# The order of ScalarE's copies, evictions and exponentials in the last attention stage, and where gate panels end

### What is the reference?

```python
proj = h @ b_w_in[i]
q, gate, q_mem, g_mem = jnp.split(proj, [BR_W, 2 * BR_W, 2 * BR_W + MEM_W], axis=-1)
y_br = diff_attention(q, k_sh, v_sh, ...)
y_mem = memory_cross_attention(q_mem, mem_n, w_mem_kv[l])
y = jnp.concatenate([y_br * silu(gate), y_mem * silu(g_mem)], axis=-1) @ w_out[l]
x = x + rms_norm_2(y, post_norm[l])

# diff_attention, for a block of 128 queries
s = jnp.einsum('bqhcd,bkhcd->bhcqk', q_blk, k)          # c: two score maps for each head
s = jnp.where(allowed, s + bias[None, :, None], -jnp.inf)
p = jax.nn.softmax(s, axis=-1)
attn = p[:, :, 0] - lam * p[:, :, 1]
o = jnp.einsum('bhqk,bkhe->bqhe', attn, v)              # then rms_norm_2 over e

# memory_cross_attention
s = jnp.einsum('bshd,bmhd->bhsm', q, k) * (HEAD_DIM ** -0.5)
o = jnp.einsum('bhsm,bmhd->bshd', jax.nn.softmax(s, axis=-1), v)
```

### Which lines change?

In the differential steps and in the steps of the second memory attention ScalarE now does three things in another order: first the copy of the transposes of u - 3, then the eviction of a gate panel that ends in this step, then the exponentials of u, and last, as before, the copy of the value product. The earlier memory attention keeps its order. The memory steps take 3, 3, 3, 3 and 4 gate pieces in turn in place of 3 each, so that the third panel ends with the last piece of memory step 4 (it ended with the first piece of step 5) and the fourth with the last piece of step 9 (it ended in step 10). TensorE's and VectorE's programs are otherwise the same.

```diff
--- before.py
+++ after.py
@@ -522,12 +522,12 @@
         GATE_PANELS = [3, 4, 5, 7]
         PIECES = [(i, m) for i in GATE_PANELS for m in range(2 * KC)]
         PLAN, at = [], 0
-        for what, steps, n in (("diff", ND + LAG + 1, 2), ("memory", 2 * MW // HD + LAG + 1, 3)):
+        for what, steps, counts in (("diff", ND + LAG + 1, [2]), ("memory", 2 * MW // HD + LAG + 1, [3, 3, 3, 3, 4])):
             for u in range(steps):
-                pieces = PIECES[at:at + n]
+                n = counts[u % len(counts)]
+                PLAN.append((what, u, PIECES[at:at + n]))
                 at += n
-                PLAN.append((what, u, pieces))
-        PLAN[-1][2].extend(PIECES[at:])
+        assert at >= len(PIECES)
 
         def head(u):
 
@@ -2719,24 +2719,33 @@
                     act(hid[:, c, :], ps[:, 0:T], ACT.Silu).then_inc(*s.signals("silu_ready"))
                     extra(c)
 
-            def attend(at, steps=None):
+            def attend(at, steps=None, panels=()):
+
+                def exponential(u):
+                    eng.wait_ge(done("max_" + at.name), u + 1)
+                    if u >= SLOTS:
+                        eng.wait_ge(*filled_at(("pt", at.name, u - SLOTS)))
+                    key = ("s", at.name, u)
+                    act(at.pslots[:, u % SLOTS, 0:at.keys(u)], bank_of(key)[:, 0:at.keys(u)], ACT.Exp,
+                        bias=at.soft[:, 0, u:u + 1], accum_out=at.soft[:, 1, u:u + 1]).then_inc(*s.empties(key))
+
+                def keep_transposed(w):
+                    eng.wait_ge(*filled_at(("pt", at.name, w)))
+                    ps = bank_of(("pt", at.name, w))
+                    if w >= 4:
+                        eng.wait_ge(*filled_at(("o", at.name, w - 4)))
+                    act(at.tslots[:, w % 4, 0:at.keys(w)], ps[:, 0:at.keys(w)], ACT.Copy)\
+                        .then_inc(*s.empties(("pt", at.name, w)))
 
                 for u in steps or range(at.n + LAG):
+                    if at.name == "memory1" and LAG <= u < at.n + LAG:
+                        keep_transposed(u - LAG)
+                    for i in panels:
+                        take_panel(i)
                     if u < at.n:
-                        eng.wait_ge(done("max_" + at.name), u + 1)
-                        if u >= SLOTS:
-                            eng.wait_ge(*filled_at(("pt", at.name, u - SLOTS)))
-                        key = ("s", at.name, u)
-                        act(at.pslots[:, u % SLOTS, 0:at.keys(u)], bank_of(key)[:, 0:at.keys(u)], ACT.Exp,
-                            bias=at.soft[:, 0, u:u + 1], accum_out=at.soft[:, 1, u:u + 1]).then_inc(*s.empties(key))
-                    if LAG <= u < at.n + LAG:
-                        w = u - LAG
-                        eng.wait_ge(*filled_at(("pt", at.name, w)))
-                        ps = bank_of(("pt", at.name, w))
-                        if w >= 4:
-                            eng.wait_ge(*filled_at(("o", at.name, w - 4)))
-                        act(at.tslots[:, w % 4, 0:at.keys(w)], ps[:, 0:at.keys(w)], ACT.Copy)\
-                            .then_inc(*s.empties(("pt", at.name, w)))
+                        exponential(u)
+                    if at.name == "memory0" and LAG <= u < at.n + LAG:
+                        keep_transposed(u - LAG)
 
 
             root_columns(("ms", 1))
@@ -2999,14 +3008,8 @@
             eng.wait_ge(*filled_at("lam2"))
             ps = bank_of("lam2")
             act(columns2[:, 34:36], ps[:, 0:2], ACT.Exp).then_inc(*s.empties("lam2"))
-            def diff_steps(steps):
+            def diff_steps(steps, panels):
                 for u in steps:
-                    if u < ND:
-                        eng.wait_ge(done("max_diff"), u + 1)
-                        for c in range(2):
-                            x = both[:, u % SLOTS, c, 0:P * (u % 2 + 1)]
-                            act(x, x, ACT.Exp, bias=soft2[:, c, u:u + 1], accum_out=sums2[:, c, u:u + 1])\
-                                .then_inc(*s.signals("exp_diff"))
                     if LAG <= u < ND + LAG:
                         w = u - LAG
                         eng.wait_ge(*filled_at(("dpt", w)))
@@ -3015,6 +3018,14 @@
                             eng.wait_ge(*filled_at(("do", w - 4)))
                         n = P * (w % 2 + 1)
                         act(tslots2[:, w % 4, 0:n], ps[:, 0:n], ACT.Copy).then_inc(*s.empties(("dpt", w)))
+                    for i in panels:
+                        take_panel(i)
+                    if u < ND:
+                        eng.wait_ge(done("max_diff"), u + 1)
+                        for c in range(2):
+                            x = both[:, u % SLOTS, c, 0:P * (u % 2 + 1)]
+                            act(x, x, ACT.Exp, bias=soft2[:, c, u:u + 1], accum_out=sums2[:, c, u:u + 1])\
+                                .then_inc(*s.signals("exp_diff"))
                     if u > LAG:
                         w = u - LAG - 1
                         eng.wait_ge(*filled_at(("do", w)))
@@ -3023,13 +3034,11 @@
                             .then_inc(*s.empties(("do", w)))
 
             for what, u, pieces in PLAN:
+                panels = [i for i, m in pieces if m == 2 * KC - 1]
                 if what == "diff":
-                    diff_steps([u])
+                    diff_steps([u], panels)
                 else:
-                    attend(memory(1), [u])
-                for i, m in pieces:
-                    if m == 2 * KC - 1:
-                        take_panel(i)
+                    attend(memory(1), [u], panels)
             eng.wait_ge(*emptied_at(("do", ND - 1)))
             for i in range(3):
                 two = slice(2 * i, 2 * i + 2)
```

### Where does the old version spend its time?

How to read it: one execution, slowest core, us unless ns; L and a number is a source line. 1 busy time by engine, 2 the same in 40 slices (tenths; PEclk the granted TensorE clock), 3 DMA queues, 4 the chain that set the end, 5 groups by cost and what they waited for, 6 DMA issues and landing times.

```text
span 1181.8 us, 19450 instructions
## 1 busy us (share of the span) xinstructions
PE 1138.8 (96%) x8463; PEld 953.0 (81%) x8463; DVE 481.6 (41%) x972; ACT 287.3 (24%) x684; POOL 53.8 (5%) x70
## 2 busy tenths in 40 slices
PE   6978999999999999999999999999999999999997
PEld 4747888888887857688888888888899788886676
DVE  8995544434225338531000000427464542505431
ACT  5612500000004255421000000233121321203442
POOL 3110011011000000000000000000013000000000
PEclk8999999999999999999999999999999999999999
DMA  9894799998733452354444341544420004552220
GB/s 297 328 343 149 249 349 350 365 353 318 292 107 115 134 169 74 122 164 149 136 165 156 124 161 36 172 143 141 126 74 5 3 2 142 182 164 82 72 72 36
DMA packets 122019, 195.64 MB, mean 166 GB/s; under 512 B 5796, under 2 KB 104782, under 8 KB 115534
## 3 DMA queue, kind: packets, MB, share of 16 engines
q1 hardware_dynamic: 110778, 131.15, 34.5%
q0 software_dynamic: 9360, 59.77, 12.9%
q10 hardware_dynamic: 1796, 3.47, 0.9%
HBM read 191.50 MB, written 1.05 MB: 163 GB/s over the span
## 4 chain that ended last, share of the span: by engine, by line
PE 87%; DVE 7%; ACT 3%; issue 1%; DMA 1%; SPq 1%; ACTq 0%; DVEq 0%
PE psum L655 65%; PE psum L1025 12%; ACT arena L2512 2%; DVE arena L1696 2%; PE psum L929 1%; PE psum L1495 1%; DVE sq L1696 1%; ACT sq L2512 1%; DVE xT L1702 1%; PE psum L1470 1%; DMA arena<-in_s_c_im 1%; DVE arena L1962 1%; PE psum L1260 1%; DVE arena L1702 1%; PE psum L1605 1%
## 5 line engine op out<-in xcount | busy, mean ns | idle before, releaser
L655 PE MATMUL psum<-hT,ring 128*128 128x256 f32 x1392 | 310.4, 380 | 1.9 <-ACT arena L2512 1.1
L655 PEld LDWEIGHTS psum<-hT,ring 128*128 128x128 f32 x1392 | 262.1, 190 | 41.1 <-issue 6.5
L2512 ACT ACTIVATE arena<-psum 128x256 f32<-128x256 f32 (+6 forms) x215 | 96.8, 475 | 635.1 <-PE psum L655 582.7
L655 PE MATMUL psum<-hT,arena 128*128 128x256 f32 (+1 forms) x960 | 162.8, 338 | 0.3 <-DVE hT L1696 0.2
L655 PEld LDWEIGHTS psum<-hT,arena 128*128 128x128 f32 (+1 forms) x960 | 141.3, 176 | 19.4 <-issue 1.3
L1696 DVE TENSOR_TENSOR arena<-arena,psum 128x256 f32<-128x256 f32 (+1 forms) x75 | 39.2, 536 | 265.8 <-ACT arena L2512 236.5
L655 PE MATMUL psum<-arena 64*64 64x64 f32 (+7 forms) x1868 | 105.7, 244 | 0.9 <-ACT arena L2512 0.5
L655 PEld LDWEIGHTS psum<-arena 64*64 64x64 f32 (+3 forms) x1868 | 84.8, 141 | 15.0 <-issue 10.9
L1025 PE MATMUL psum<-arena,ring 128*128 128x256 f32 x384 | 85.0, 380 | 0.0
L1025 PEld LDWEIGHTS psum<-arena,ring 128*128 128x128 f32 x384 | 72.6, 190 | 11.0 <-issue 1.2
L655 PE MATMUL psum<-ring,arena 128*128 128x256 f32 (+2 forms) x288 | 73.2, 415 | 0.5 <-ACT arena L2512 0.5
(11 more groups left out here) (258 smaller groups left out, 1157.0 us busy)
## 6 DMA issues: line engine op xcount, KB each, us to landing
aring<-in_ada_w POOLq DMA_DIRECT2D x36, 1024.0 KB, 8.0
ring<-in_a_w_in SPq DMA_DIRECT2D x14, 1024.0 KB, 5.4
arena<-in_ffn_w_gate SPq DMA_DIRECT2D x12, 1024.0 KB, 8.2
arena<-in_ffn_w_up SPq DMA_DIRECT2D x12, 1024.0 KB, 8.0
ring<-in_ffn_w_down SPq DMA_DIRECT2D x12, 1024.0 KB, 5.3
ring<-in_ffn_w_gate SPq DMA_DIRECT2D x10, 1024.0 KB, 9.3
ring<-in_ffn_w_up SPq DMA_DIRECT2D x10, 1024.0 KB, 7.2
arena<-in_ffn_w_down SPq DMA_DIRECT2D x10, 1024.0 KB, 5.1
```

Source lines behind the costliest of these rows:

```text
L655: return eng.matmul(dst, w, x, start=first, stop=last)
L2512: return eng.activation(dst, x, f, **k)
```

### What were the times without the change?

| what | before |
|---|---|
| time, median of 3 runs | 1184.34 us (1180.72 to 1187.31) |
| time of the profiled execution | 1183.66 us |
| its span in the trace | 1181.8 us |
| TensorE busy (PE) | 1138.8 us, 96% of the span |
| VectorE busy (DVE) | 481.6 us, 41% |
| ScalarE busy (ACT) | 287.3 us, 24% |
| the last attention stage | from 1074 to 1139 us of the span |

### Faster or slower?

The kernel needs nearly the same time, 0.39% less.

| | before | after |
|---|---|---|
| time, median of 20 runs | 1183.25 us | 1178.57 us |
| time of the profiled execution | 1183.66 us | 1178.55 us |
| its span | 1181.8 us | 1176.7 us |

The ratio of the times is 0.9961 with a 95% interval of 0.9950 to 0.9971, so the change takes 3.4 to 5.9 us off, about 4.7 us, and lies within half a per cent, as forecast.

A forecast was written before the change was run, and what follows sets the result against it. A loop through VectorE, ScalarE and TensorE bounds the differential part, TensorE the memory part. Terms -3.1 - 0.9 - 0.7 + 0.3 = -4.4 us take 1184.3 to 1179.9 us, range 1176.2 to 1183.8 us.

The forecast's parts named there:

- The loop through ScalarE's copy: Differential steps, last attention stage: copy behind two exponentials delays TensorE's scores; VectorE idles 3.21 us, of which 3.1 counted as gain.
- That the copy alone frees VectorE: Differential steps: putting the copy ahead of the exponentials cuts the loop, so nearly all of 3.21 us idle should go.
- cost of 0.3 us: Panel steps: exponentials now wait for the panel's last gate piece and its eviction, counted as about 0.3 us lost.
- The drain: Behind the last scores: TensorE's 1.22 us wait for the copy goes; 0.9 us counted, since the last probabilities bind next.
- The memory part: Memory steps: TensorE, the limit, waits 0.78 us for the panel ending in mid-step; ending at a step's end gains 0.7.
- The strongest rival of the forecast: Four panel steps each lose an exponential pair, 1.09 us, starving VectorE, and the loop closes again: 1188.7 us; slower 0.04.

### Why the total was forecast well, though part of the reason was wrong

The main cause of the gain is that VectorE no longer waits in the differential steps of the last attention stage: from its first operation to its last long score-plus-bias pair it took 21.89 us in place of 25.45, the starts of its long steps (256 keys) 4.15 us apart in place of 4.97 to 5.40. TensorE's granted clock was 1.00 in this stretch before and after. It took two moves together. With ScalarE's copy of the transposes and the eviction of a finished gate panel both ahead of the exponentials, and nothing else changed, the stretch was 21.88 us and the kernel took 0.9975 (0.9951 to 0.9999) of the time before.

- **The loop through ScalarE's copy: right, and undersized.** The prediction said that TensorE waited for a copy behind two exponentials, and VectorE for TensorE's next scores, and counted 3.1 us. Gained were 3.56 us. The idle brackets sum to 3.21 us, but in unbroken work VectorE starts such a pair some 0.09 us before the operation ahead of it ends: after the change one began at 1096.95 us, while the one ahead ran from 1096.55 for 0.49 us, to 1097.04. Four waits hide 0.36 us in this way; spacings of starts show it, brackets don't. That it was this loop is shown by half a dose: with the copy between the two exponentials the undisturbed spacing was 4.49 us, half a microsecond under 4.97, the length of one exponential (0.49 to 0.51 us).
- **That the copy alone frees VectorE: wrong.** The prediction gave the copy nearly all of the gain, although it had seen that one of the four waits held one at the gate panel's bank as well, and booked the eviction's new place as a cost of 0.3 us. With the copy alone ahead VectorE's stretch fell by 1.01 us only. TensorE, then further ahead, met the gate panel's bank at step 8, rested 1.80 us until ScalarE had emptied it behind the exponentials, and worked on at a granted clock of 0.50; that step lost 2.54 us. Of these the lower clock took 1.54 us, by the length of the gate pieces and scores (2.04 and 1.23 us in place of 1.03 and 0.70), which leaves an estimate of 1.0 us for the bank. The bank binds at a granted clock of 1.00, too: with the copy between the two exponentials TensorE waited 0.68 us for it, and the step took 5.39 us where the others took 4.49. The eviction ahead of the exponentials, with all of the change but the copy, lost 1.12 us: 0.81 at the lower clock, and 0.30 at 1.00 in the step behind the panel's end, whose exponentials had waited for the eviction. So one move gave 1.01 us, the other -1.12 us, both together 3.57 us; without the lower clock the first two would be 2.5 and -0.3 us, by an estimate from the figures above, and still 1.3 us short of both together. The cost of 0.3 us was there with the old place of the copy, but not in the whole change, where the spacing is 4.15 us across the panel's step too. The Trainium skill, page "TensorE: Matmul & The Clock Gate", section "Architectural detail: the array is 16× 32×32, not 1× 128×128", says that ScalarE's queue is a strict FIFO. The trace with the copy alone ahead agrees: the panel's last piece ended at about 1088.6 us, and its eviction waited for exponentials that ended after 1090.4 us.
- **The drain: the right size, by luck.** In the steps behind the last scores TensorE's wait for a copy was to go, and the last probabilities to bind next; counted were 0.9 us, measured 0.93. But not the last probabilities bind there now. TensorE's transpose waits 1.02 us, until 1099.85 us, and the trace names ScalarE's evictions as its releaser, those that stand behind the last exponentials. By the code the one that counts empties the bank of an older value product, since transposes and value products take three banks in turn; the probabilities were there at 1099.27 us (VectorE's last operation on them began at 1098.92 and took 0.35).
- **The memory part: right, and undersized.** TensorE's wait for the bank of a panel that ended in mid-step was to go; counted were 0.7 us, measured 0.98. The end of a panel in mid-step cost more than its wait of 0.78 us: from the score of memory step 5 to that of step 6 TensorE took 4.08 us (1121.38 to 1125.46) where the next step took 3.07, a surplus of 1.01. With the counts of gate pieces alone changed, the part lost 0.99 us, so the new order of ScalarE in the memory steps is worth nothing. The plan alone also brought 0.34 us behind the stage, which wasn't forecast: the last eviction no longer stands in front of the squares that TensorE sums next.
- **The clock behind the stage: not forecast.** 24 products took 4.44 us in place of 2.94 at a granted clock of 0.50, and gave 1.50 us back. From the stage's first mark to the end the pieces sum to 4.34 us, against 4.4 us forecast and about 4.7 us measured. Gains of 5.84 us, where 4.7 us less a cost of 0.3 us were counted, and the loss of 1.50 us that wasn't seen nearly cancel each other: that the total is better than its terms is luck.

The strongest rival of the forecast, exponentials that starve VectorE behind matmuls and panels, did not come about: with both moves made VectorE waited for nothing in these steps. With all of the change made but the copy left at its old place exponentials did wait for a panel, but it cost 0.30 us in that step, not the 1.09 us that the rival counted for each, and the kernel took 1.0009 (0.9989 to 1.0029) of the time before.

### What carries over to other kernels?

When one operation is moved ahead on an in-order engine, ask what the engine that it frees will meet next: here the copy freed TensorE, which ran into a bank that the same ScalarE empties late, and only both moves together paid. Size a wait by the spacing of starts with and without it, not by the idle time alone. Let a group that fills a single shared bank end where other work stands between it and the next one.

### What did the runs show of the hardware?

TensorE's granted clock fell to 0.50, the 1.2 GHz level, at two kinds of place. In the runs with one of the two differential moves it fell after TensorE had rested, once right behind a rest of 1.80 us and once some 1.5 us behind the end of a rest of 2.23 us, and the work there took up to twice as long (2.04 against 1.03 us). Yet in both traces of the kernel before, and in the one with the counts of gate pieces alone changed, a rest of 2.23 us in the same step was followed by a granted clock of 1.00. Behind the stage it fell in all six changed kernels, after or in the course of 24 products with one column each and four transposes: the same work ended at 1.00 in both traces of before. So neither a rest nor that work brings it on by itself in these traces.

The Trainium skill, page "TensorE: Matmul & The Clock Gate", section "Part 1: The HAM clock gate (the "warmup" mystery)", says that a monitor of TensorE's activity passes half of the clock pulses, 1.2 GHz, when the engine was idle, and that it runs freely of the kernel, so that the same work can meet it in another phase. The levels agree with the rows here, and so do the two falls after a rest. The falls behind the stage don't agree with a fall for idleness: in the trace of the whole change TensorE was busy for 0.84 to 1.00 of each microsecond from 1130 to 1136 us, and was granted 0.50 from then on. That a phase decides would fit falls that don't follow one edit, but eight traces, in which the kernel before never showed the fall behind the stage and the changed ones always did, don't settle it.
